# Short-conv/S5 block on eight cores: where two small tables are queued, where three jobs stand on TensorE, and when a buffer is given back

## The chip, the cores and the metric

The kernel runs on all 8 cores of one Trainium2 chip, the same program on each, with no exchange between them. Its time is the device time of the slowest core, in microseconds. All tensors are float32; some of the products are made from numbers split into a rounded part and a remainder.

## What is computed

```python
h = RMSNorm_pre(x)                                   # x: 512 tokens of 2048
b, c, v, z_conv, u, z_ssm = split(h @ w_in)          # six parts of 1024 columns
y_conv = b * causal_dwconv3(c * v) * silu(z_conv)
y_ssm  = s5(u) ; y = gelu(y) ; y = y * sigmoid(y @ w_glu + b_glu)
y_ssm  = y * silu(z_ssm)
out = x + RMSNorm_post(concat(y_conv, y_ssm) @ w_out)
```

s5 is a diagonal complex recurrence over time: 64 groups of 16 channels with 64 states each. Its input matrix B and output matrix C are small tables of 0.5 MB each (both parts, real and imaginary).

## The kernel before, in words

Each core makes 64 output tokens. It holds a window of all 512 tokens (`xs`), since the recurrence needs u of every earlier token; all other projections are made for the core's own 64 tokens, two more of them for the convolution's halo.

**The stream of units.** The weights come as 136 units of 128x1024 floats (512 KB), in one order that is written out by hand. A unit named "u" holds four row tiles of the columns of one quarter of u: 16 units, at the places `U_AT` of the stream, four for each quarter. The others are 16 units each of "c", "v", "b", "zc" and "zs", 8 of "g" (w_glu) at `G_AT`, and 32 of "out" (w_out). TensorE takes them in that order. An ordinary unit is two 64x512 products (L1031), one of "c" and "v" four 32x512 products and two for the halo (L1076, L1080). A u unit is 48 products of 128x256 (L1046): 32 with the rounded weights `w_hi`, 16 with the remainder `w_lo`. `w_hi` has three buffers; ScalarE fills them (`rounded`, L557 to L563, steps ("hi", n) of its order), VectorE then makes `w_lo` (L808).

**Buffers and loads.** `w_raw` is a ring of 9 buffers, and 11 more lie in the region of `hx` and come free with the last u units. SP (the sync engine's queue) issues every load: `load(i)` waits until the unit that last used the buffer is done (L378) and starts the transfer (L379). The eight pieces of `xs`, 512 KB each, are issued in the same queue at the places `X_AT` (L384). ScalarE starts the transfers of B (`b_nat`, L544) and C (`c_nat`, L546) in its own queue, ahead of its work on pieces 3 and 5 of `xs`.

**Jobs.** Between units TensorE does small jobs, placed by `_JOBS`: a tuple (after, what, which, slot) puts a job behind a step of the stream (a u unit counts four steps, any other unit one). "bT" transposes the padded B table (L1141), "sums" adds up the squares for the norm (L1124), "lam", "v" and "bu" (L1164, L1176, L1102) build the state's inputs, "y" applies C to the states of a quarter (L1185), "halo" and "turn" (L1152, L1147) bring finished rows into the layout of the gates.

**The other engines' orders.** `DVE_ORDER` and `ACT_ORDER` are written by hand too. At the start ScalarE rounds the pieces of `xs` (L548), squares them (L555), makes the two sines (`angles`, L536), pads B (`pad`, L656) and rounds the first u units. VectorE makes `h_own` and `h_halo` (("own", g), L802 and L803), the remainders (L738), the sums of squares, then the norms, the C table multiplied out (L766 to L772), and from there on the recurrence, quarter by quarter, in eight pieces each (L846 to L896). GpSimd makes the tables of powers (L479 to L525) from 50 us to 185 us of the span and nothing after that.

**The end.** The last 16 units are of "out" with `mix_low`, which needs y of the last quarter, gelu, the "g" product and a sigmoid. Then ScalarE squares the two halves of the result (L681), TensorE adds the rows over both halves of the partitions (L1198), VectorE multiplies the second half by the gain (L959) and makes the mean (L997), ScalarE takes the root (L721), and VectorE makes its reciprocal, one step of refinement and the output (L1001 to L1007).

Of the kernel before, what the change touches and what calls it, by code (L numbers as in the profile page):

```python
# [103 lines left out]
X_AT = {0: 0, 1: 2, 2: 2, 3: 6, 4: 7, 5: 7, 6: 10, 7: 11}  # L104
B_LOAD_AT = 3
# [10 lines left out]
    (19, "bT", 0, 0), (19, "bT", 1, 1), (21, "sums", 0, 0), (22, "bT", 2, 1), (22, "bT", 3, 0), (25, "rows", 0, 1),  # L116
    (29, "uT", 0, 0), (38, "halo", 0, 1), (38, "turn", "c", 0), (45, "lam", (0, 0), 2), (45, "lam", (0, 1), 1),
    (45, "lam", (0, 2), 0), (46, "lam", (0, 3), 2), (49, "v", (0, 0), 1), (49, "v", (0, 1), 0), (53, "bu", 0, -1),
    (61, "lam", (1, 0), 0), (61, "lam", (1, 1), 1), (61, "lam", (1, 2), 2), (62, "lam", (1, 3), 0),
    (67, "v", (1, 0), 1), (67, "v", (1, 1), 2), (67, "y", 0, 0), (67, "uT", 1, 3), (67, "halo", 1, 1),  # L120
    (67, "turn", "v", 2), (91, "bu", 1, -1), (94, "lam", (2, 0), 0), (94, "lam", (2, 1), 1), (94, "lam", (2, 2), 2),
# [1162 lines left out]
```

## Time and profile before

| | us |
|---|---|
| median of 3 runs | 301.98 |
| the three runs | 297.47, 302.04, 301.98 |
| the profiled execution | 297.49 |
| its span, slowest core (7) | 295.7 |
| spans of all cores | 290.5 to 295.7 |
| TensorE busy, core 7 | 261.9 (89%) |
| moved from memory, core 7 | 78.66 MB, mean 266 GB/s |

A span runs from a core's first to its last instruction; the profiled execution's own time is 1.8 us longer than the longest span. All times of the rows below count from the start of the core's span. Every row is of core 7 where no other core is named. A line number such as L1046 is one of the code above.

### The profile page before, as it was taken

Reading aid. Unit: us, or ns where it says so; the run is one execution under the profiler, and the core shown is the slowest. Engines: PE = TensorE matmul, PEld = TensorE weight load, DVE = VectorE, ACT = ScalarE, POOL = GpSimd, SP = SyncE. Lnnn points to the kernel's source line nnn. Section 1 sums busy time; section 2 is a strip of 40 time slices with the busy share of each in tenths; the row PEclk is TensorE's granted clock in tenths of the full one; section 3 lists DMA queues with packets and bytes.
Section 4 is the critical chain, followed back from the end, with each engine's and each line's share of the span. In section 5 each row is a group of like instructions: output and inputs, shape, how many; then the busy total and the mean of one; then the engine's idle time right before and its main releaser. Section 6 shows DMA issues by size and latency. Waiting matters only on the chain.

```text
span 295.7 us, 5492 instructions; the slowest of 8 cores (290.5 to 295.7 us)
## 1 busy us (share of the span) xinstructions
PE 261.9 (89%) x2168; PEld 163.1 (55%) x2168; DVE 163.7 (55%) x262; ACT 85.9 (29%) x139; POOL 153.9 (52%) x325
## 2 busy tenths in 40 slices
PE   0599895999999999999999996999999998966980
PEld 0186562758574765767663942755979753322330
DVE  0577655499610099749960995305993119931013
ACT  0855649431322110561002202426300231003011
POOL 0488888899999999999997299000000000000000
PEclk9999996999999999999999998999999999967997
DMA  6999999748669949699899999999989999999933
GB/s 141 301 326 312 305 326 349 239 111 251 189 218 243 278 109 226 204 234 290 234 241 313 314 294 293 328 325 308 325 228 309 334 342 265 370 313 330 318 134 72
DMA packets 21962, 78.66 MB, mean 266 GB/s; under 512 B 2608, under 2 KB 2736, under 8 KB 21936
## 3 DMA queue, kind: packets, MB, share of 16 engines
q1 hardware_dynamic: 21360, 77.08, 85.4%
q10 hardware_dynamic: 576, 1.23, 1.3%
q8 instruction: 17, 0.28, 0.4%
q14 instruction: 9, 0.07, 0.1%
HBM read 77.78 MB, written 0.52 MB: 265 GB/s over the span
## 4 chain that ended last, share of the span: by engine, by line
PE 67%; DVE 13%; DMA 13%; ACT 3%; issue 2%; DVEq 0%; SPq 0%; ACTq 0%
PE psum L1046 26%; PE psum L1031 18%; PE psum L1076 8%; DMA xs<-window 7%; DMA w_raw<-weights 6%; PE psum L1080 5%; PE psum L1176 3%; DVE by_sin L890 2%; PE psum L1164 2%; DVE state L892 2%; DVE state L886 2%; PE psum L1141 1%; PE psum L1185 1%; DVE prod L852 1%; DVE state L874 1%
## 5 line engine op out<-in xcount | busy, mean ns | idle before, releaser
L1046 PEld LDWEIGHTS psum<-w_hi,hx 128*128 128x128 f32 x512 | 63.2, 193 | 11.1 <-issue 5.8
L1046 PE MATMUL psum<-w_hi,hx 128*128 128x256 f32 x512 | 67.2, 288 | 1.5 <-ACT w_hi L563 1.5
L1076 PE MATMUL psum<-w_raw,h_own 128*32 128x512 f32 x256 | 44.0, 635 | 10.6 <-DMA w_raw<-weights 10.6
L808 DVE TENSOR_TENSOR w_lo<-w_raw,w_hi 128x1024 fp32r<-128x1024 f32 x16 | 21.2, 1333 | 46.4 <-ACT w_hi L563 46.3
L1031 PE MATMUL psum<-w_raw,h_own 128*64 128x512 f32 x192 | 45.3, 617 | 0.0
L1046 PE MATMUL psum<-w_lo,hx 128*128 128x256 f32 x256 | 33.5, 283 | 0.0
L1080 PE MATMUL psum<-w_raw,h_halo 128*32 128x512 f32 x128 | 33.1, 624 | 0.0
L1046 PEld LDWEIGHTS psum<-w_lo,hx 128*128 128x128 f32 x256 | 31.9, 192 | 0.0
L852 DVE TENSOR_TENSOR prod<-v_sb,b_nat 128x512 f32<-128x512 f32 x16 | 17.5, 1133 | 19.7 <-ACT v_sb L636 18.0
L563 ACT ACTIVATE w_hi<-w_raw 128x1024 fp32r<-128x1024 f32 x16 | 16.9, 1057 | 38.5 <-DMA w_raw<-weights 34.4
L1031 PEld LDWEIGHTS psum<-w_raw,h_own 128*64 128x64 f32 x192 | 13.2, 140 | 24.6 <-issue 23.6
L1076 PEld LDWEIGHTS psum<-w_raw,h_own 128*32 128x32 f32 x256 | 9.2, 112 | 23.4 <-issue 12.0
L1031 PE MATMUL psum<-w_raw,mix_low 128*64 128x512 f32 x64 | 15.6, 649 | 2.3 <-DVE mix_low L955 2.3
L628 ACT ACTIVATE lam_t<-psum 128x512 f32<-128x512 f32 x16 | 8.6, 600 | 27.4 <-PE psum L1164 27.3
L1031 PE MATMUL psum<-w_raw,mix_top 128*64 128x512 f32 x64 | 15.8, 636 | 0.7 <-DVE u_own L734 0.7
L738 DVE SCALAR_TENSOR_TENSOR hx<-xs,par,hx 128x512 fp32r<-128x512 f32 x16 | 11.5, 757 | 6.7 <-ACT hx L548 6.7
L1080 PEld LDWEIGHTS psum<-w_raw,h_halo 128*32 128x32 f32 x128 | 7.9, 116 | 13.0 <-issue 12.9
L421 POOL TENSOR_TENSOR cross<-turn 128x16 f32<-128x16 f32 (+5 forms) x24 | 14.6, 607 | 0.0
L427 POOL TENSOR_SCALAR prep<-prep 128x32 f32<-128x32 f32 x27 | 12.7, 472 | 2.3
L548 ACT ACTIVATE hx<-xs,par 128x512 fp32r<-128x512 f32 x16 | 10.7, 717 | 8.9 <-DMA xs<-window 8.9
L420 POOL TENSOR_TENSOR turn<-turn 128x16 f32<-128x16 f32 (+5 forms) x24 | 13.3, 554 | 0.0
L1031 PEld LDWEIGHTS psum<-w_raw,mix_low 128*64 128x64 f32 x64 | 5.4, 150 | 11.8 <-issue 11.8
(181 smaller groups left out, 374.4 us busy)
## 6 DMA issues: line engine op xcount, KB each, us to landing
w_raw<-weights SPq DMA_DIRECT2D x136, 512.0 KB, 10.4
xs<-window SPq DMA_DIRECT2D x8, 512.0 KB, 16.3
b_nat<-b_in ACTq DMA_DIRECT2D x1, 512.0 KB, 9.6
c_nat<-c_in ACTq DMA_DIRECT2D x1, 512.0 KB, 9.0
x_res<-own SPq DMA_DIRECT2D x1, 512.0 KB, 15.4
g_post<-norm_post_g SPq DMA_DIRECT2D x2, 256.0 KB, 15.6
result<-x_res SPq DMA_DIRECT2D x4, 128.0 KB, 2.4
par<-small ACTq DMA_DIRECT2D x1, 171.0 KB, 9.8
```

What stands on the lines that cost most here:

```text
L420: tt(dst, src, on_both(by[:, 0, :], m), mult)
L421: link(tt(cross[:, :, :, 0:m], src, on_both(by[:, 1, :], m), mult))
L427: return pool.tensor_scalar(out_, in_, s1, None, op0)
L548: act.activation(hx[:, k, 0, :], xs[:, k, :], ACT.Copy, scale=col("g_pre", k)).then_inc(h_hi_ready, 1)
L563: act.activation(w_hi[n % HI][:, :], w_raw[BUFFER[i]][:, :], ACT.Copy).then_inc(w_hi_ready, 1)
L738: return dve.scalar_tensor_tensor(out=out_, in0=in0, scalar=scalar, in1=in1, op0=op0, op1=op1)
L808: tt(w_lo[BUFFER[i]][:, :], w_raw[BUFFER[i]][:, :], w_hi[n % HI][:, :].bitcast(F32), sub).then_inc(w_lo_ready, 1)
L852: ins = tt(prod[:, :, :, half, :], v_sb[:, half, :, :, :], by, mult)
L1031: ins = pe.matmul(psum[h * OWN:(h + 1) * OWN, bank, :], left, raw[:, h * N:(h + 1) * N], start=first, stop=last)
L1046: ins = pe.matmul(psum[:, U_BANK + t // 2, t % 2 * UN:(t % 2 + 1) * UN], hx[:, k, h_part, t * P:(t + 1) * P], (lo if w_part else hi)[:, c ...
L1076: pe.matmul(psum[at:at + QTOK, bank, :], h_own[:, k, q * QTOK:(q + 1) * QTOK], raw[:, h * N:(h + 1) * N], start=k == 0, stop=k == KT - 1)
L1080: ins = pe.matmul(psum[at:at + QTOK, HALO_BANK[n], :], h_halo[:, k, :], raw[:, h * N:(h + 1) * N], start=k < 2, stop=k >= KT - 2)
```

## The change

Eight edits:

1. B and C are loaded in SP's queue, B right behind unit 12, C right behind unit 20, and no more in ScalarE's. Piece 5 of `xs` goes one unit later, behind unit 7.
2. VectorE makes the `own` rows of pieces 1 and 3 ahead of the first two remainders of weights.
3. ScalarE fills `decay` for the first quarter ahead of ("hi", 4) and of taking u, not behind it.
4. The job "y" of the second quarter stands two steps later, at 107.
5. The last three u units stand one place earlier in the stream, so one more unit of "zs" comes after them; "y" of the last quarter goes from step 163 to 161 and "turn g" from 167 to 166.
6. A semaphore `w_hi_read` is raised inside a u unit, at the last product that reads `w_hi`; ScalarE waits for it and for `w_lo`, not for the end of the whole unit.
7. ScalarE takes a square root whose result nobody reads ahead of its wait for the last unit, so that the root's table is in place.
8. VectorE makes mean and variance first and multiplies the second half by the gain behind them.

```diff
-U_AT = (1, 5, 8, 13, 18, 23, 31, 38, 47, 52, 63, 77, 88, 92, 93, 94)
+U_AT = (1, 5, 8, 13, 18, 23, 31, 38, 47, 52, 63, 77, 88, 91, 92, 93)
...
-X_AT = {0: 0, 1: 2, 2: 2, 3: 6, 4: 7, 5: 7, 6: 10, 7: 11}
-B_LOAD_AT = 3
+X_AT = {0: 0, 1: 2, 2: 2, 3: 6, 4: 7, 5: 8, 6: 10, 7: 11}
+TABLES_AT = (12, 20)
...
-    (94, "lam", (2, 3), 3), (94, "turn", "b", 0), (105, "y", 1, 1), (109, "turn", "zc", 2), (119, "v", (2, 0), 3),
+    (107, "y", 1, 1),
...
             load(i)
+            if i == TABLES_AT[0]:
+                sp.dma_start(b_nat[:, :, :, :], b_in).then_inc(b_loaded, 16)
+            if i == TABLES_AT[1]:
+                sp.dma_start(c_nat[:, :, :, :], c_in).then_inc(c_loaded, 16)
...
-            if g == B_LOAD_AT:
-                act.dma_start(b_nat[:, :, :, :], b_in).then_inc(b_loaded, 16)
-            if g == B_LOAD_AT + 2:
-                act.dma_start(c_nat[:, :, :, :], c_in).then_inc(c_loaded, 16)
...
             if n >= HI:
-                act.wait_ge(units_done, U_AT[n - HI] + 1)
+                act.wait_ge(w_hi_read, n - HI + 1)
+                act.wait_ge(w_lo_ready, n - HI + 1)
...
+        act.activation(fin[:, 3:4], stats[:, 1, 0:1], ACT.Sqrt)
         act.wait_ge(units_done, UNITS)
...
-        dve.wait_ge(z_squared, 2)
-        link(gained(1))
...
         ts(mean, mean, 1.0 / D, mult, EPS, add).then_inc(out_mean, 1)
+        dve.wait_ge(z_squared, 2)
+        gained(1)
...
+                    if (h_part, c, t) == (1, UQ - 1, NTILE - 1):
+                        ins.then_inc(w_hi_read, 1)
```

How the instructions stand on SP's queue at the start, before (a unit's load is `w_raw<-weights`, a piece of the window `xs<-window`):

```order
12 L379 DMA w_raw7_56<-weights 128x1024
13 L379 DMA w_raw8_57<-weights 128x1024
14 L379 DMA w_raw0_49<-weights 128x1024
15 L384 DMA xs_103<-window 128x1024
16 L379 DMA w_raw1_50<-weights 128x1024
17 L384 DMA xs_103<-window 128x1024
18 L379 DMA w_raw2_51<-weights 128x1024
19 L379 DMA w_raw3_52<-weights 128x1024
20 L379 DMA w_raw4_53<-weights 128x1024
```

and after:

```order
14 L419 DMA w_raw8_57<-weights 128x1024
15 L419 DMA w_raw0_49<-weights 128x1024
16 L424 DMA xs_103<-window 128x1024
17 L419 DMA w_raw1_50<-weights 128x1024
18 L424 DMA xs_103<-window 128x1024
19 L419 DMA w_raw2_51<-weights 128x1024
20 L419 DMA w_raw3_52<-weights 128x1024
21 L427 DMA b_nat_133<-b_in 128x1024
22 L419 DMA w_raw4_53<-weights 128x1024
```

B now stands three transfers behind the last piece of `xs` (units 11 and 12, then B itself), in a queue where before there was none of it.

How the job "y" of the second quarter (L1185, L1229 in the changed file) stands on TensorE between the units of "zc", before:

```order
144 L1031 MATMUL psum<-w_raw0_49,h_own_100 64x512 x2
145 L1185 MATMUL psum<-state_125,c_all_138 32x64 x16
146 L1031 MATMUL psum<-w_raw1_50,h_own_100 64x512 x2
147 L1031 MATMUL psum<-w_raw2_51,h_own_100 64x512 x2
148 L1031 MATMUL psum<-w_raw3_52,h_own_100 64x512 x2
```

and after:

```order
144 L1073 MATMUL psum<-w_raw0_49,h_own_100 64x512 x2
145 L1073 MATMUL psum<-w_raw1_50,h_own_100 64x512 x2
146 L1073 MATMUL psum<-w_raw2_51,h_own_100 64x512 x2
147 L1229 MATMUL psum<-state_125,c_all_138 32x64 x16
148 L1073 MATMUL psum<-w_raw3_52,h_own_100 64x512 x2
```

Two units now run ahead of the job that waits for the state.

VectorE's last steps, before:

```order
195 L959 TENSOR_TENSOR z_gained<-psum,g_post 128x512 x2
196 L997 TENSOR_REDUCE fin<-psum 128x1
197 L735 TENSOR_SCALAR fin<-fin 128x1
198 L1001 RECIPROCAL fin<-fin 128x1
```

and after:

```order
195 L1001 TENSOR_TENSOR z_gained<-psum,g_post 128x512
196 L1037 TENSOR_REDUCE fin<-psum 128x1
197 L777 TENSOR_SCALAR fin<-fin 128x1
198 L1001 TENSOR_TENSOR z_gained<-psum,g_post 128x512
199 L1043 RECIPROCAL fin<-fin 128x1
```

The second multiplication by the gain has moved from ahead of the mean to between the mean and the reciprocal, on the same engine.

## Rows read from the trace of the kernel before

**Rows 1.** The page's first line.
```profile
span 295.7 us, 5492 instructions; the slowest of 8 cores (290.5 to 295.7 us)
```

**Rows 2.** Spans and mean granted clock of the cores.
```profile
core 3: 295.2 us, clock 0.976
```

**Rows 3.** Core 3, chain of waits at its end: start, duration, what.
```profile
268.30 17.28 DMA w_raw<-weights
...
285.63 1.10 PE psum L1031 x4
...
287.46 1.28 ACT L721
```

**Rows 4.** Core 3, timeline: start, duration, engine, line, operation, idle before.
```profile
283.14 1.08 PE L1031 MATMUL psum<-w_raw,mix_low 128*64 128x512 f32 x4 [0.20 <-DMA w_raw<-weights]
```

**Rows 5.** Stretches: length, busy per engine, granted clock, DMA share, GB/s.
```profile
23.00:42.00 19.00, 18.05 (x152) 13.41 (x144) 13.49 (x24) 9.56 (x15) 16.17 (x35) 1.00 1.00 313
...
54.00:142.00 88.00, 88.00 (x862) 59.54 (x864) 55.71 (x72) 24.32 (x43) 83.56 (x153) 1.00 0.76 216
...
157.00:285.00 128.00, 117.72 (x936) 69.94 (x934) 64.91 (x94) 27.74 (x44) 19.97 (x31) 0.95 0.97 310
```

**Rows 6.** Chain of waits at the start.
```profile
21.16 20.83 DMA xs<-window
...
53.98 0.98 PE psum L1124 x8
```

**Rows 7.** Timeline of ScalarE and TensorE at the start.
```profile
42.08 1.34 ACT L548 ACTIVATE hx<-xs,par 128x512 fp32r<-128x512 f32 x2 [2.47 <-DMA xs<-window]
...
46.03 1.32 ACT L656 ACTIVATE b_pad<-b_nat,par 128x512 f32<-128x512 f32 x2
...
47.49 1.94 PE L1141 MATMUL psum<-par,b_pad 128*128 128x128 f32 x8 [3.83 <-ACT b_pad L656]
```

**Rows 8.** DMA issues: B on the page; then SP's queue and a unit's time to landing.
```profile
b_nat<-b_in ACTq DMA_DIRECT2D x1, 512.0 KB, 9.6
...
22.66 3.75 SPq L379 DMA_DIRECT2D w_raw<-weights  x3
...
DMA to landing us min/median/max: 3.7/10.4/22.2
```

**Rows 9.** Stretches as in rows 5, of core 7, then of core 1.
```profile
46.00:49.40 3.40, 1.91 (x12) 1.61 (x14) 2.35 (x5) 3.14 (x6) 2.90 (x7) 0.54 1.01 360
...
46.00:49.40 3.40, 1.89 (x12) 1.40 (x16) 2.41 (x5) 3.14 (x6) 1.74 (x4) 0.78 0.99 346
```

**Rows 10.** Timeline where the first rows of "c" are turned.
```profile
77.48 1.34 ACT L666 ACTIVATE c_all<-c_nat,par 128x512 f32<-128x512 f32 x2 [6.60 <-DVE c_nat L772]
...
80.27 0.95 PE L1152 MATMUL psum<-par,halo_c 128*128 128x4 f32 x8
```

**Rows 11.** Waits of TensorE from 157 to 262 us: total, times, longest.
```profile
PE psum L1185 <- DVE state L738: 4.3, 2, 2.5
...
PE psum L1031 <- DVE u_own L734: 0.7, 1, 0.7
```

**Rows 12.** Timeline behind the last quarter's y.
```profile
262.23 3.68 PE L1031 MATMUL psum<-w_raw,y 128*64 128x512 f32 x8 [1.02 <-ACT y L710]
...
271.66 15.59 PE L1031 MATMUL psum<-w_raw,mix_low 128*64 128x512 f32 x64 [2.26 <-DVE mix_low L955]
```

**Rows 13.** Timeline of the last steps.
```profile
288.01 0.69 DVE L959 TENSOR_TENSOR z_gained<-psum,g_post 128x512 f32<-128x512 f32 x1 [6.10 <-ACT z_scratch L681]
...
288.03 0.28 PE L1198 MATMUL psum<-fin,par 128*64 128x2 f32 x4 [0.78 <-ACT z_scratch L681]
288.73 0.16 DVE L997 TENSOR_REDUCE fin<-psum 128x1 f32<-128x2 f32 x1
288.93 0.15 DVE L735 TENSOR_SCALAR fin<-fin 128x1 f32<-128x1 f32 x1
...
289.52 0.16 DVE L1001 RECIPROCAL fin<-fin 128x1 f32<-128x1 f32 x1 [0.44 <-ACT fin L721]
```

More of the change, by code:

```diff
@@ L115 @@
 _JOBS = [
[L116 to L121, printed above, removed]
[5 rows of a table removed]
+    (19, "bT", 0, 0),
+    (19, "bT", 1, 1),
+    (21, "sums", 0, 0),
+    (22, "bT", 2, 1),
+    (22, "bT", 3, 0),
+    (25, "rows", 0, 1),
+    (29, "uT", 0, 0),
+    (38, "halo", 0, 1),
+    (38, "turn", "c", 0),
+    (45, "lam", (0, 0), 2),
+    (45, "lam", (0, 1), 1),
+    (45, "lam", (0, 2), 0),
+    (46, "lam", (0, 3), 2),
+    (49, "v", (0, 0), 1),
+    (49, "v", (0, 1), 0),
+    (53, "bu", 0, -1),
+    (61, "lam", (1, 0), 0),
+    (61, "lam", (1, 1), 1),
+    (61, "lam", (1, 2), 2),
+    (62, "lam", (1, 3), 0),
+    (67, "v", (1, 0), 1),
+    (67, "v", (1, 1), 2),
+    (67, "y", 0, 0),
+    (67, "uT", 1, 3),
+    (67, "halo", 1, 1),
+    (67, "turn", "v", 2),
+    (91, "bu", 1, -1),
+    (94, "lam", (2, 0), 0),
+    (94, "lam", (2, 1), 1),
+    (94, "lam", (2, 2), 2),
+    (94, "lam", (2, 3), 3),
+    (94, "turn", "b", 0),
+    (107, "y", 1, 1),
+    (109, "turn", "zc", 2),
+    (119, "v", (2, 0), 3),
+    (119, "v", (2, 1), 0),
+    (119, "uT", 2, 1),
+    (119, "lam", (3, 0), 2),
+    (119, "lam", (3, 1), 3),
+    (119, "lam", (3, 2), 0),
+    (119, "lam", (3, 3), 1),
+    (123, "bu", 2, -1),
+    (136, "y", 2, 0),
+    (147, "v", (3, 0), 1),
+    (147, "v", (3, 1), 2),
+    (147, "uT", 3, 3),
+    (147, "turn", "zs", 0),
+    (150, "bu", 3, -1),
+    (161, "y", 3, 0),
+    (166, "turn", "g", 1),
 ]
@@ L138 @@
 DVE_ORDER = (
-    ("own", 0), ("rest", 0), ("sum", 0), ("lo", 0), ("own", 1), ("rest", 1), ("sum", 1), ("rest", 2), ("own", 2),
-    ("sum", 2), ("lo", 1), ("own", 3), ("rest", 3), ("sum", 3), ("rest", 4), ("own", 4), ("rest", 5), ("sum", 4),
+    ("own", 0), ("rest", 0), ("sum", 0), ("own", 1), ("lo", 0), ("rest", 1), ("sum", 1), ("rest", 2), ("own", 2),
+    ("sum", 2), ("own", 3), ("lo", 1), ("rest", 3), ("sum", 3), ("rest", 4), ("own", 4), ("rest", 5), ("sum", 4),
     ("lo", 2), ("own", 5), ("sum", 5), ("rest", 6), ("own", 6), ("rest", 7), ("sum", 6), ("own", 7), ("sum", 7),
@@ L156 @@
     ("round", 7), ("angles", 0), ("square", 6), ("pad", 0), ("square", 7), ("hi", 3), ("bT", 0), ("bT", 1),
-    ("pad", 1), ("root", 0), ("bT", 2), ("bT", 3), ("hi", 4), ("u", 0), ("decay", 0), ("hi", 5), ("uT", 0),
+    ("pad", 1), ("root", 0), ("bT", 2), ("bT", 3), ("decay", 0), ("hi", 4), ("u", 0), ("hi", 5), ("uT", 0),
     ("cpad", 0), ("chunk", 0), ("halo", 0), ("turn", "c"), ("hi", 6), ("lam", (0, 0)), ("lam", (0, 1)),
@@ L329, in build @@
     w_loaded = [sem(f"w_loaded{s}") for s in range(RAW)]
+    w_hi_read = sem("w_hi_read")
     w_hi_ready, w_lo_ready, units_done = sem("w_hi_ready"), sem("w_lo_ready"), sem("units_done")
```

4 rows, old and new, of the table _JOBS are left out of this document.

## The prediction, made before the changed kernel ran

> **What bounds the kernel now.** I read the spans first, then the chain of waits of two cores, then the stretches, then the timelines at the places of the edits.
>
> The profiled execution took 297.49 us, 1.8 us more than the longest span [rows 1]; my sum is made against it. It equals the fastest of the three runs shown. The other two stand 4.5 us higher, so the median, 301.98, is one of those; the range allows for the same lift.
>
> The page shows core 7 and a chain of TensorE work to the end. That misleads, and the reader should look at a second core. Core 3 is only 0.5 us shorter [rows 2]. Its chain ends on one transfer: the last weights, issued 17.3 us before they land at 285.6, then one unit of 1.1 us, then the closing steps [rows 3]. Before each of its last units TensorE waits for weights [rows 4]. So the end is set by the stream of transfers. The stretches say from where on: from 157 to 285 us the DMA share is 0.97 at 310 GB/s, from 54 to 142 us it is 0.76 at 216 GB/s while TensorE is busy all 88.00 us of 88.00 [rows 5]. This makes three stages. Until about 54 us transfers and the start-up chain bound it. From 54 to about 150 us TensorE does, and loads go out as it frees buffers. From there on bytes do: some 76 units' worth of 0.524 MB (128 us at 310 GB/s), 1.69 us each. A gain in the first two stages starts the third earlier and counts in full. A gain of TensorE inside the third counts for nothing, as long as the queue stays filled.
>
> **Edit 1, the tables' queue.** The start-up chain runs over the transfers of xs until 42.0 [rows 6]. ScalarE waits for the last piece, rounds it at 42.08, loads the sines' table, squares, and pads B at 46.03; TensorE waits 3.83 us for that and begins "bT" at 47.49 [rows 7]. Both tables move from ahead of this piece to behind it. At 313 GB/s [rows 5] one 0.524 MB transfer is 1.67 us, so the last piece lands 3.35 us earlier, at 38.6. The padding would then be due 4.0 us later, at 42.7. But B now stands behind units 11 and 12 in the same queue: three transfers of 1.67 us after 38.6 is 43.7. So B becomes the last thing waited for, by 1.0 us. Padding at 43.8, "bT" at 45.2 in place of 47.49: **2.2 us** gained. Piece 5 behind unit 7 changes nothing there, since two units still stand behind it before anything waits. C now lands near 57 (behind unit 20); the finished C table is first wanted at 77.48 [rows 10], 20 us later, so it is covered.
>
> Bounds of B's arrival: SP issues it behind the three loads of 22.66 to 26.4 [rows 8], after the first two of them, near 23.9. A transfer from SP took 3.7 to 22.2 us to land [rows 8], so 27.6 to 46.1. In the first case the padding is due at 42.7 and 3.35 us are gained, in the second 0.1. I take 43.7 since the queue is drained in order at a known rate.
>
> B issued in ScalarE's queue landed in 9.6 us, while loads issued by SP at that time took up to 22.2 [rows 8]: a table in a queue of its own went past those that waited. The Trainium skill (DMA: Bandwidth & Descriptors, "Queues, rings and completion order") says that each DMA engine takes turns between the queues that have work. By it the moved table loses its turn and waits behind all that SP issued before; that is the fourth rival below.
>
> **The clock behind it.** While TensorE waited, its granted clock fell: 0.54 of full speed in core 7 from 46 to 49.4, and 0.78 in core 1 [rows 9], that is partly at 1.2 GHz in place of 2.4. The "sums" job comes at 53.98 [rows 6], 6.5 us behind "bT"; at the full clock I estimate 3.6: half of the 1.94 us of "bT" [rows 7] and two units of 1.3. Edit 1 shortens the wait from 3.83 to some 2.9 us (unit 8 lands earlier too, so TensorE gets to its wait about 1 us earlier). Whether that keeps the clock up is not shown. Between 0.5 us lost and 2.9 us gained I take nothing: a wait of nearly the same length stands at the same place.
>
> **Does it reach 150 us?** GpSimd's tables do not move, and TensorE meets its first ones with room. The tight place is the turning of "c" at 80.27, for which ScalarE first copies the C table from 77.48, released by VectorE [rows 10]. ScalarE needs about 2.5 us from there, so the room is 0.3 us. But VectorE's chain begins with the norms, which hang on "sums", so it moves along. Cost 0; edit 3 takes 0.6 us from ScalarE's work behind u. Edit 2 and edit 6 shorten waits of engines that TensorE does not wait for in this stage: 0.
>
> **Edits 4 and 5.** TensorE waits for the state twice, 4.3 us in all, the longest 2.5 [rows 11]. Two units now stand ahead of the first; one alone is 1.1 us [rows 3], back to back 0.9, so 1.7 us of it is filled. The wait of 0.7 us for the last u [rows 11] is filled by the unit that now follows. Of the waits behind the last y, 1.02 and 2.26 us [rows 12], about 1.9 us is filled. This is 4.3 us of TensorE's time, all within the stage bound by bytes: **0 us** on core 3 and its like. On core 7, which ran behind its transfers at the end, it takes away the 0.5 us by which its last unit ended behind core 3's (271.66 + 15.59 = 287.25 [rows 12] against 286.73 [rows 3]). Nothing that SP waits for comes later.
>
> **Edits 7 and 8.** The root's table load takes 1.28 us [rows 3] and leaves the path. What is late next is VectorE. Before, the row product ends at 288.31, the multiplication by the gain runs 288.01 to 288.70, the mean follows at 288.73 and 288.93, and the reciprocal comes at 289.52 [rows 13]. After, the mean can begin at 288.34 and end 0.35 us later, at 288.69; the multiplication (0.69 us) now stands there, and the reciprocal follows at 289.42. **0.1 us** is gained, not 1.28: the load had been hidden by the same multiplication. The cover of the new load is the wait of some 6 us for the last unit.
>
> The Trainium skill (ScalarE: Activation LUTs, "What ACT_TABLE_LOAD costs") gives 1283 ns for the load and about 1380 ns of drain with it. The load agrees with the row; a drain is not seen, and VectorE's wait of 0.44 us before the reciprocal caps the gain of either. If the full 2.66 us lay on the path, the sum would be 2.6 us lower.
>
> **Sum.** Core 3: 295.2 - 2.2 - 0.1 = 292.9. Core 7: 295.7 - 2.2 - 0.1 - 0.5 = 292.9. With 1.8 us around the span: **294.7 us**, 0.9% faster.
>
> **Rivals.**
> - *The clock stays up.* The wait at "bT" is shorter, and core 1 against core 7 shows that a little decides it [rows 9]. Against: the wait is still near 3 us. Some 2.4 us more: 292.3.
> - *Every filled wait pays,* as it would if the transfers were not the bound: for it, core 7's own chain is TensorE to the end; against, rows 3 to 5. 297.5 - 2.2 - 4.3 - 0.1 = 290.9.
> - *The gain is given back at 80 us:* VectorE makes the C table no earlier, since something that doesn't move with TensorE (GpSimd beside it) slows it there; for it, ScalarE waited 6.60 us for that table and only 0.3 us is left to TensorE [rows 10]; against, the chain starts with the norms. TensorE then waits there for what it had won: 297.4, only the end's 0.1 gained. The change would then not do what it says.
> - *Slower: B comes too late.* If B lands behind everything queued with it, at the place where unit 13 did before (47.4), padding begins 1.4 us later than now, and the longer wait holds the half clock for 1.7 us of work more: 297.5 + 1.4 + 1.7 = 300.6. It decides from a landing of B after 45.9 on. Against: the rate of 313 GB/s in order.
>
> **How the numbers follow.** Forecast 0.5, clock kept 0.2, every wait pays 0.1, given back 0.12, B too late 0.08. The range takes in the early B with the clock kept (297.5 - 3.35 - 2.9 - 0.1 = 291.2) at its low end, and at its high end the forecast lifted by the 4.5 us between the runs of before (299.2): 291.3 to 299.3. The forecast's own range is 293.5 to 296. A measurement of this kernel can tell about 2%, 6 us. Faster by more, below 291.5, needs the second rival or the first with an early B: 0.18. Slower by more has only a small part of the last rival: 0.04. Within 2%: 0.78.
>
> **What would show it.** Right: the last piece of xs is rounded near 38.7 and B padded near 43.8 with ScalarE waiting for B by about 1 us; "sums" near 51.8; busy TensorE from 52 to 149; DMA share 0.97 behind that, and the last unit of most cores waiting for weights, near 283; waits for the state at the second y gone with the end unmoved; the reciprocal 1.4 us behind the last square, not 0.3. Wrong: TensorE never waiting for weights in the last 20 us; "bT" later than 46; a wait of over 1 us at L1152 near 78.

## The result

| | before | changed |
|---|---|---|
| median | 298.12 us (16 runs, 297.16 to 312.3) | 295.39 us (16 runs, 292.94 to 311.89) |
| profiled execution | 297.49 us | 295.63 us |
| spans of the cores in it | 290.5 to 295.7 us | 285.7 to 293.8 us |

The ratio is 0.9901, with a 95% interval of 0.9877 to 0.9924: about 1% faster, which is within 2%. Some executions of either kernel take 1.4 to 6.5% longer than its fastest, most of them with a low granted clock on one die; the ratios leave these out, but the profiled executions of e1_tables and e3_tail are of this kind (on cores 6 and 7, behind the issue of unit 61).

### The profile page after: what moved, and what is told of

It is laid out like the page before. It is cut to its first block, busy times and chain, and to the rows that moved or that the text cites. A ratio compares the mean times of both kernels' runs of the same rounds, so it can differ in the third digit from the quotient of the medians.

```text
span 293.8 us, 5490 instructions; the slowest of 8 cores (285.7 to 293.8 us)
## 1 busy us (share of the span) xinstructions
PE 257.7 (88%) x2168; PEld 160.0 (54%) x2168; DVE 161.7 (55%) x262; ACT 85.6 (29%) x140; POOL 152.7 (52%) x325
## 4 chain that ended last, share of the span: by engine, by line
PE 66%; DMA 23%; DVE 6%; ACT 1%; issue 1%; SPq 1%; DVEq 0%
PE psum L1088 28%; DMA w_raw<-weights 15%; PE psum L1073 14%; PE psum L1120 9%; DMA b_nat<-b_in 7%; PE psum L1124 5%; PE psum L1208 3%; PE psum L1220 3%; PE psum L1185 1%; DVE prod L894 1%; DVE halves L896 1%; DVE state L928 1%; PE psum L1146 1%; ACT w_hi L604 1%; PE psum L1191 1%
## 5 line engine op out<-in xcount | busy, mean ns | idle before, releaser
L1120 PE MATMUL psum<-w_raw,h_own 128*32 128x512 f32 x256 | 43.0, 627 | 9.7 <-DMA w_raw<-weights 9.7
L1073 PE MATMUL psum<-w_raw,h_own 128*64 128x512 f32 x192 | 44.1, 599 | 1.2 <-DMA w_raw<-weights 1.2
L1124 PE MATMUL psum<-w_raw,h_halo 128*32 128x512 f32 x128 | 31.9, 607 | 0.0
L1073 PEld LDWEIGHTS psum<-w_raw,h_own 128*64 128x64 f32 x192 | 12.6, 136 | 25.0 <-issue 20.9
L894 DVE TENSOR_TENSOR prod<-v_sb,b_nat 128x512 f32<-128x512 f32 x16 | 15.0, 980 | 19.1 <-ACT v_sb L677 17.1
L471 POOL TENSOR_SCALAR prep<-prep 128x32 f32<-128x32 f32 x27 | 13.6, 504 | 2.3
L465 POOL TENSOR_TENSOR cross<-turn 128x16 f32<-128x16 f32 (+5 forms) x24 | 13.7, 570 | 0.0
L1073 PEld LDWEIGHTS psum<-w_raw,mix_low 128*64 128x64 f32 x64 | 4.5, 136 | 15.2 <-DMA w_raw<-weights 9.1
```

The lines of the kernel that those rows point to most:

```text
L465: link(tt(cross[:, :, :, 0:m], src, on_both(by[:, 1, :], m), mult))
L471: return pool.tensor_scalar(out_, in_, s1, None, op0)
L894: ins = tt(prod[:, :, :, half, :], v_sb[:, half, :, :, :], by, mult)
L1073: ins = pe.matmul(psum[h * OWN:(h + 1) * OWN, bank, :], left, raw[:, h * N:(h + 1) * N], start=first, stop=last)
L1120: pe.matmul(psum[at:at + QTOK, bank, :], h_own[:, k, q * QTOK:(q + 1) * QTOK], raw[:, h * N:(h + 1) * N], start=k == 0, stop=k == KT - 1)
L1124: ins = pe.matmul(psum[at:at + QTOK, HALO_BANK[n], :], h_halo[:, k, :], raw[:, h * N:(h + 1) * N], start=k < 2, stop=k >= KT - 2)
```

## The profile after

The page's first line answers to [rows 1], and the list of cores to [rows 2]:

```profile
span 293.8 us, 5490 instructions; the slowest of 8 cores (285.7 to 293.8 us)
```

```profile
core 6: 293.8 us, clock 0.981
```

The slowest core is now core 6. Eight microseconds lie between the cores (five before), so the slowest core alone says little. Where I could I compare means over the eight cores.

The chain of waits of core 6 (start, duration, what), which answers to [rows 3, 6]:

```profile
23.82 21.56 DMA b_nat<-b_in
46.88 1.77 PE psum L1185 x8
...
53.27 1.54 PE psum L1088 x12
...
265.95 18.56 DMA w_raw<-weights
```

The start-up chain now runs over B and no longer over the pieces of `xs`. The end still hangs on the last weights. The stretches of core 6 (columns as in [rows 5]) show the same three stages:

```profile
23.00:39.00 16.00, 14.44 (x116) 11.43 (x113) 13.01 (x24) 9.80 (x16) 13.81 (x28) 1.00 1.00 311
54.00:142.00 88.00, 88.00 (x855) 58.40 (x855) 56.06 (x76) 24.10 (x43) 83.60 (x153) 1.00 0.75 224
157.00:283.00 126.00, 113.36 (x928) 67.48 (x924) 64.95 (x94) 29.20 (x46) 19.10 (x30) 0.99 0.97 312
```

The rates are those of before: 312 GB/s at a share of 0.97 against 310. The timeline of the last unit of core 6, with its wait for weights as in [rows 4]:

```profile
284.56 1.08 PE L1073 MATMUL psum<-w_raw,mix_low 128*64 128x512 f32 x4 [0.19 <-DMA w_raw<-weights]
```

At the start, the timeline of core 6 answers to [rows 7] (start, duration, engine, line, operation, in brackets the idle time and what ended it):

```profile
39.55 1.34 ACT L588 ACTIVATE hx<-xs,par 128x512 fp32r<-128x512 f32 x2 [2.49 <-DMA xs<-window]
...
45.41 1.33 ACT L697 ACTIVATE b_pad<-b_nat,par 128x512 f32<-128x512 f32 x2 [1.81 <-DMA b_nat<-b_in]
...
46.88 1.77 PE L1185 MATMUL psum<-par,b_pad 128*128 128x128 f32 x8 [3.96 <-ACT b_pad L697]
48.58 1.94 PE L1120 MATMUL psum<-w_raw,h_own 128*32 128x512 f32 x8
```

ScalarE is through with the last piece 2.5 us earlier than in [rows 7], and then idles 1.81 us for B. TensorE waits about as long as core 7 did (3.96 us against 3.83), and its next unit still runs at half speed: 1.94 us for eight products. In core 5 the wait was 2.90 us and the clock stayed up:

```profile
45.55 1.06 PE L1185 MATMUL psum<-par,b_pad 128*128 128x128 f32 x8 [2.90 <-ACT b_pad L697]
46.55 1.07 PE L1120 MATMUL psum<-w_raw,h_own 128*32 128x512 f32 x8
```

The granted clock (the third number from the end) says the same, for core 6 and then for core 5, as in [rows 9]:

```profile
46.00:52.00 6.00, 5.12 (x32) 2.22 (x32) 2.61 (x3) 5.98 (x10) 3.89 (x17) 0.72 0.91 322
```

```profile
46.00:49.40 3.40, 3.40 (x31) 1.23 (x30) 2.61 (x3) 3.40 (x6) 3.13 (x10) 1.00 0.99 341
```

At the place of [rows 10], in core 6, the C table is copied 2.5 us earlier than it was in core 7, and "c" is turned 1.7 us earlier, with no wait of TensorE:

```profile
74.93 1.33 ACT L707 ACTIVATE c_all<-c_nat,par 128x512 f32<-128x512 f32 x2 [5.92 <-DVE c_nat L814]
...
78.58 0.95 PE L1196 MATMUL psum<-par,halo_c 128*128 128x4 f32 x8
```

The moved jobs, in core 3: the waits of TensorE from 157 to 262 us as in [rows 11], then the timeline of the unit ahead of the second y, of the second and of the last y:

```profile
PE psum L1229 <- DVE state L780: 3.5, 1, 3.5
PE psum L1088 <- ACT w_hi L604: 2.7, 2, 1.4
PE psum L1073 <- DMA w_raw<-weights: 1.5, 1, 1.5
```

```profile
179.38 1.08 PE L1073 MATMUL psum<-w_raw,h_own 128*64 128x512 f32 x4 [1.50 <-DMA w_raw<-weights]
180.39 0.69 PE L1229 MATMUL psum<-state,c_all 128*32 128x64 f32 x32
...
258.46 1.10 PE L1229 MATMUL psum<-state,c_all 128*32 128x64 f32 x32 [3.46 <-DVE state L780]
259.50 3.68 PE L1073 MATMUL psum<-w_raw,mix_top 128*64 128x512 f32 x8
262.97 2.60 PE L1073 MATMUL psum<-w_raw,y 128*64 128x512 f32 x8
...
269.28 6.23 PE L1073 MATMUL psum<-w_raw,mix_low 128*64 128x512 f32 x28 [1.25 <-DVE mix_low L997]
```

On this core the second y no longer waits (2.5 us before), but the unit ahead of it now waits 1.50 us for its weights. In core 2, which doesn't wait for weights there, a part of the wait is left:

```profile
177.69 0.69 PE L1229 MATMUL psum<-state,c_all 128*32 128x64 f32 x32 [0.74 <-DVE state L780]
```

The last y, put two units earlier, waits longer (3.46 us; 1.75 before), and behind that wait core 3 runs at half clock: the next eight products take 3.68 us. Core 7 had the same 3.68 us before the change, behind the short wait [rows 12]. Over the cores, three of eight ran at half clock behind the last y before, and seven of eight do now. The last stretch of "out" begins at 269.28; before, in the same core, at 269.25. On this core nothing is left there of the start's gain.

The last steps, in core 6, as in [rows 13]:

```profile
285.68 0.60 ACT L722 ACTIVATE z_scratch<-psum 128x512 f32<-128x512 f32 x1 [9.11 <-PE psum L1073]
...
286.75 0.16 DVE L1037 TENSOR_REDUCE fin<-psum 128x1 f32<-128x2 f32 x1 [10.90 <-PE psum L1242]
286.95 0.15 DVE L777 TENSOR_SCALAR fin<-fin 128x1 f32<-128x1 f32 x1
287.02 0.68 DVE L1001 TENSOR_TENSOR z_gained<-psum,g_post 128x512 f32<-128x512 f32 x1
...
287.62 0.15 DVE L1043 RECIPROCAL fin<-fin 128x1 f32<-128x1 f32 x1
```

## Where the time went, over all cores

These are means over the eight cores of each profiled execution, in microseconds from the start of the span, worked out from landings of transfers and from the first instruction of a unit or job, its weight load included, which begins some 0.03 us ahead of the product that a timeline shows. The load of unit 61 is issued when TensorE frees its buffer, so it marks the end of the stage that TensorE bounds. Kernels with one letter ran on one chip, and no letter stands where the chip isn't known; chips differ by up to 1.5 us in when the pieces of `xs` are in, so compare within a letter first. The experiments are explained in the next section.

| kernel | chip | last `xs` in | B in | "bT" | "sums" | unit 13 | unit 61 issued | ratio to before, 95% interval |
|---|---|---|---|---|---|---|---|---|
| before | | 42.4 | 32.7 | 47.90 | 53.62 | 54.51 | 151.3 | 1 |
| changed | | 39.0 | 44.6 | 46.05 | 51.17 | 52.06 | 148.8 | 0.9901, 0.9877 to 0.9924 |
| e1_tables | a | 38.9 | 44.1 | 45.76 | 50.43 | 51.32 | 148.1 | 0.9936, 0.9893 to 0.9979 |
| e2_jobs | a | 41.9 | 32.6 | 47.36 | 53.29 | 54.17 | 150.9 | 0.9948, 0.9909 to 0.9988 |
| e8_late_b | a | 38.6 | 50.0 | 51.46 | 57.31 | 58.20 | 155.0 | 1.0100, 1.0060 to 1.0139 |
| e7b_both | a | 38.8 | 40.5 | 46.28 | 47.63 | 48.51 | 145.3 | 0.9766, 0.9711 to 0.9821 |
| e3_tail | b | 40.8 | 32.0 | 46.26 | 51.60 | 52.49 | 149.3 | 0.9985, 0.9956 to 1.0013 |
| e4_half_old_jobs | b | 37.6 | 43.0 | 44.45 | 49.19 | 50.08 | 146.8 | 0.9783, 0.9715 to 0.9850 |
| e5_half_all | b | 37.4 | 43.1 | 44.62 | 49.93 | 50.82 | 147.6 | 0.9760, 0.9711 to 0.9809 |
| e6_b_behind_x | b | 37.5 | 39.4 | 43.00 | 47.01 | 47.90 | 144.7 | 0.9769, 0.9736 to 0.9801 |
| e7_bT_later | c | 38.9 | 44.2 | 45.78 | 48.16 | 49.10 | 147.0 | 0.9802, 0.9752 to 0.9851 |
| e9_orders | c | 42.2 | 32.7 | 47.68 | 53.06 | 53.95 | 150.7 | 1.0014, 0.9981 to 1.0047 |
| e10_root_only | c | 41.9 | 32.3 | 47.34 | 52.18 | 53.07 | 149.8 | one execution only |
| e11_y_back | d | 38.9 | 40.5 | 44.35 | 48.72 | 49.60 | 146.4 | 0.9816, 0.9776 to 0.9856 |

Three things stand in it. "bT" moved by 1.9 us and "sums" by 2.4 with the change. From unit 13 to unit 61 every row but that of e7 has 96.7 to 96.9 us: what is won or lost by unit 13 is passed on whole to unit 61. And B lands behind the last piece by 1.9 us (e6, next in the queue), 5.6 us (changed, two units between) and 11.4 us (e8, six between): some 1.6 to 1.9 us for each transfer of 0.524 MB, in the order of issue.

## The experiments

**e1_tables.** The kernel before with edit 1 alone:

```diff
-X_AT = {0: 0, 1: 2, 2: 2, 3: 6, 4: 7, 5: 7, 6: 10, 7: 11}
-B_LOAD_AT = 3
+X_AT = {0: 0, 1: 2, 2: 2, 3: 6, 4: 7, 5: 8, 6: 10, 7: 11}
+TABLES_AT = (12, 20)
```

> The kernel before with the tables' queue alone changed (B and C issued by SP behind units 12 and 20, piece 5 behind unit 7). Theory, that this one edit is the whole gain: "bT" begins about 2.0 us earlier and the run is 2.0 to 2.5 us shorter than before, ratio 0.992 to 0.993. Rival, that the jobs' places or the tail carry most: less than 1 us, ratio 0.997 or more. Rival, given back at 80 us: "bT" 2 us earlier, unit 61 issued no earlier, ratio 1.000.

Measured: ratio 0.9936, 1.9 us less. Against e2, which has the old queues on the same chip, "bT" is 1.6 us earlier and unit 61 2.8. By these values the edit carries about two thirds of the whole, but the interval leaves room for 0.6 to 3.2 us, so the timed runs alone shut out neither "all of it" nor "less than 1 us"; the earlier "bT" speaks against the second. Nothing was given back at 80 us: no core waits at the turning of "c", and unit 61 is earlier.

**e2_jobs.** The kernel before with edits 4 and 5 alone:

```diff
-U_AT = (1, 5, 8, 13, 18, 23, 31, 38, 47, 52, 63, 77, 88, 92, 93, 94)
+U_AT = (1, 5, 8, 13, 18, 23, 31, 38, 47, 52, 63, 77, 88, 91, 92, 93)
-    (105, "y", 1, 1)
+    (107, "y", 1, 1)
-    (163, "y", 3, 0), (167, "turn", "g", 1)
+    (161, "y", 3, 0), (166, "turn", "g", 1)
```

> The kernel before with only the jobs' places changed (second-quarter y two steps on, last units of u a step forward, last y and last turning forward). Theory, bytes set the end: TensorE's waits for the state at the second y shrink by 3 to 4 us, its waits for weights grow by as much, and the time stays within 0.5 us of before, ratio 0.998 to 1.001. Rival, every filled wait pays: 4.3 us shorter, ratio 0.986.

Measured: 0.9948, between the two expectations. "Every filled wait pays" (0.986) is refuted. The interval, 0.9909 to 0.9988, leaves out no change as well, but only just: the jobs were worth 1.5 us, with 0.4 to 2.7 possible. The profiled execution shows less. In the mean of the cores the wait at the second y falls from 2.40 us before to 0.22, while the waits for weights from 157 us on grow from 1.3 to 2.2 us and the wait at the last y grows by 1.7. From the issue of unit 61 to the start of the last unit it is 132.6 us, against 132.9 before. This is the forecast's mechanism, a filled wait that comes back as a wait for weights; how far it goes in the timed runs stays open.

**e4_half_old_jobs and e5_half_all.** To see what the jobs are worth with the bytes out of the way, 54 units are loaded by half, and the other half of the buffer keeps what an earlier unit left; e4 has the old places of the jobs as well (the lines of e2, reversed).

```diff
-            sp.dma_start(w_raw[BUFFER[i]][:, :], weights[i]).then_inc(w_loaded[BUFFER[i]], 16)
+            last = max((j for j in range(i) if BUFFER[j] == BUFFER[i]), default=U_AT[0])
+            n = N if i >= 58 and unit_of(i)[0] != "u" and unit_of(last)[0] != "u" else UW
+            sp.dma_start(w_raw[BUFFER[i]][:, 0:n], weights[i][:, 0:n]).then_inc(w_loaded[BUFFER[i]], 16)
```

> The kernel after the change, but with the jobs' places of before (second-quarter y, last units of u, last y and last turning), and with 54 of the units from 58 on loaded by half (512 of 1024 columns): 14.2 MB less of weights, the other half of those buffers holds what an earlier unit left. Theory, bytes set the end of the kernel as it is: with fewer of them TensorE's waits for weights from 157 us on go, and the run is 4 to 7 us shorter than with all bytes (295), near 289. Rival, TensorE's own chain sets the end: under 1 us shorter.

> The kernel after the change with all of its edits, and with the same 54 units loaded by half (14.2 MB less). To be compared with e4_half_old_jobs, which differs in the jobs' places alone. Theory, the moved jobs save TensorE 3 to 4 us that the bytes hide: with fewer bytes they show, and this one is 2.5 to 4 us shorter than e4_half_old_jobs. Rival, the moved jobs save TensorE nothing (a wait moves to another place): the two are within 1 us.

Measured: 0.9783 and 0.9760. So 14.2 MB less, which is 45 us of transfers at 312 GB/s, shortens the changed kernel by 1.4% only (0.9760 against 0.9901, about 4 us). No core waits for weights in its last 20 us any more: TensorE's own chain lies that close behind the bytes. The timelines of core 0, of e4 and then of e5, show the last y and behind it the last 16 units (64 products), without a stop for weights:

```profile
253.57 0.69 PE L1231 MATMUL psum<-state,c_all 128*32 128x64 f32 x32 [1.74 <-DVE state L782]
255.28 1.94 PE L1075 MATMUL psum<-w_raw,y 128*64 128x512 f32 x8 [1.02 <-ACT y L753]
257.02 1.92 PE L1075 MATMUL psum<-w_raw,mix_top 128*64 128x512 f32 x8
261.79 13.95 PE L1075 MATMUL psum<-w_raw,mix_low 128*64 128x512 f32 x64 [2.26 <-DVE mix_low L999]
```

```profile
252.34 0.69 PE L1231 MATMUL psum<-state,c_all 128*32 128x64 f32 x32 [3.46 <-DVE state L782]
252.96 3.23 PE L1075 MATMUL psum<-w_raw,mix_top 128*64 128x512 f32 x8
255.97 2.34 PE L1075 MATMUL psum<-w_raw,y 128*64 128x512 f32 x8
...
262.02 13.95 PE L1075 MATMUL psum<-w_raw,mix_low 128*64 128x512 f32 x64 [1.25 <-DVE mix_low L999]
```

In e4 the last y, its answer and "mix_low" are waited for by 1.74, 1.02 and 2.26 us, 5.0 in all; in e5, with two units moved from ahead of y to behind it, by 3.46, 0 and 1.25, 4.7 in all. The place is worth 0.3 us, and the two groups of eight products behind the longer wait run at half clock for a part: 3.23 and 2.34 us in place of 1.92 and 1.94, so this core loses 1.7 us. The short wait doesn't always spare the clock: two of the eight cores of e4 run at half clock there, six of e5, and in the mean e5 loses 0.9 us. From the issue of unit 61 to the start of the last unit the means are 128.7 us (e4) and 126.4 (e5), so the jobs save TensorE 2.3 us, 1.7 of it at the second y (2.47 us of waiting in the mean, then 0.79); the timed ratios differ by 0.2%, 0.7 us, which the intervals don't separate. My expectation of 2.5 to 4 us between the two missed: in the traces the saving is there, but smaller, and the timed runs don't rule out the rival, under 1 us.

**e8_late_b.** The changed kernel with B behind unit 16: `TABLES_AT = (16, 20)`.

> The kernel after the change with B issued behind unit 16 in place of unit 12, four transfers later. Theory, that B's landing sets the start of "bT" and that the start is passed on to the end in full: B lands 4 x 1.67 = 6.7 us later, "bT" begins 6 to 7 us later than after the change, the end comes 6 to 9 us later (the more the longer the low clock holds), that is slower than before by 1.0 to 2%. Rival, that slack between the start-up and the stage bound by bytes absorbs a late start: the end moves by under 3 us, so that the run is at or below the time of before.

Measured: 1.0100, 2.0% over the changed kernel, or 5.9 us. B lands 5.4 us later in the mean, "bT" begins 5.4 later, unit 61 is issued 6.2 later. The timeline of core 3:

```profile
49.54 1.33 ACT L697 ACTIVATE b_pad<-b_nat,par 128x512 f32<-128x512 f32 x2 [6.79 <-DMA b_nat<-b_in]
...
51.02 1.94 PE L1185 MATMUL psum<-par,b_pad 128*128 128x128 f32 x8 [8.49 <-ACT b_pad L697]
```

The delay is passed on to the end, with no slack on the way. It also measures the rival "B comes too late": edit 1 would have lost by this mechanism, had B been put a few places further back.

**e6_b_behind_x.** The changed kernel with B right behind the last piece of `xs`, ahead of units 11 and 12: `TABLES_AT = (11, 20)`, and `load(i)` stands behind the two tables' lines.

> The kernel after the change with B issued right behind the last piece of xs, ahead of units 11 and 12; "bT" at its old place. Theory, B is waited for by some 4 us (ScalarE) and the padding is next behind it: B lands 2 to 4 us earlier, the padding is then held by ScalarE's own rounding and squaring, "bT" begins 1 to 2 us earlier than after the change, and the run is 1 to 2 us shorter than it (ratio to before near 0.985). Rival, the gain of the run with both edits comes from the jobs' two steps alone: "bT" earlier by under 0.5 us, the run as long as after the change, ratio 0.990.

Measured: 0.9769, 1.3% under the changed kernel, more than I expected; by the two intervals 0.9 to 1.7%. Against e4 and e5 on the same chip, which start as the changed kernel does, "bT" is 1.5 us earlier and "sums" 2.6. The extra 1.0 us is the clock: "sums" follows "bT" by 3.8 to 4.2 us on seven of eight cores, against three of eight in e4 and one in e5. These 2.6 us are 0.9%; the rest of the 1.3% the traces don't account for. Core 3, timeline and the stretch from 46 to 54 us:

```profile
42.28 1.32 ACT L697 ACTIVATE b_pad<-b_nat,par 128x512 f32<-128x512 f32 x2
43.75 1.07 PE L1185 MATMUL psum<-par,b_pad 128*128 128x128 f32 x8 [1.41 <-ACT b_pad L697]
```

```profile
46.00:54.00 8.00, 8.00 (x71) 6.83 (x64) 5.38 (x21) 6.95 (x11) 6.97 (x29) 1.00 1.00 328
```

ScalarE no longer waits for B, and TensorE waits 1.41 us.

**e7b_both and e7_bT_later.** The other way to take TensorE's wait out is to put units 11 and 12 into it. e7 is the changed kernel with this alone, e7b has it together with the place of B of e6.

```diff
-    (19, "bT", 0, 0),
-    (19, "bT", 1, 1),
+    (21, "bT", 0, 0),
+    (21, "bT", 1, 1),
```

> The kernel after the change with B issued right behind the last piece of xs (ahead of units 11 and 12) and the first two "bT" jobs two steps later, so that units 11 and 12 stand in TensorE's wait. Theory, that the start-up chain bounds the end: B lands 1 to 3 us earlier, TensorE's wait falls from some 3 us to about 1 or less, the granted clock stays up, unit 61 is issued 2 to 4 us earlier than after the change and the run is 2 to 4 us shorter than it, ratio to before 0.977 to 0.983. Rival, that the start-up no longer bounds once the edit is in (the bytes do from the start): under 0.5 us, ratio to before 0.990.

> The kernel after the change with the first two "bT" jobs two steps later, so that TensorE computes units 11 and 12 ahead of them; B stays behind unit 12. After the change "bT" waits 2.7 to 4.1 us and "sums" comes 3.8 to 6.6 us behind it. Theory, what costs is TensorE's idle time and the low clock behind it, not B's landing by itself: the two units fill the wait, B's table is ready at 46 as before, and unit 13 starts 2.5 to 3.5 us earlier than after the change, ratio to before 0.977 to 0.981, as with B moved. Rival, B's landing counts: the jobs wait all the same behind the two units, unit 13 starts under 1 us earlier, ratio 0.987 to 0.990.

Measured: 0.9766 and 0.9802 (0.9752 to 0.9851). Within the intervals either remedy alone brings as much as both together. In e7 unit 13 starts at 49.10 in the mean, 3.0 us ahead of the changed kernel, with B landing hardly earlier (44.2). In core 3 the waits are short:

```profile
45.23 1.07 PE L1185 MATMUL psum<-par,b_pad 128*128 128x128 f32 x8 [0.51 <-ACT b_pad L697]
47.72 1.02 PE L1168 MATMUL psum<-par,square_sum 128*128 128x2 f32 x8 [1.43 <-DVE square_sum L830]
```

Six of its cores still lose 1.2 to 1.6 us between unit 13 and unit 61. In core 7 it is the clock again, soon behind those waits: the next "bT" takes 1.91 us in place of 1.03 to 1.07.

```profile
51.07 1.91 PE L1185 MATMUL psum<-par,b_pad 128*128 128x128 f32 x8
```

**e3_tail and e10_root_only.** The kernel before with edits 7 and 8, and with edit 7 alone:

```diff
+        act.activation(fin[:, 3:4], stats[:, 1, 0:1], ACT.Sqrt)
         act.wait_ge(units_done, UNITS)
...
-        dve.wait_ge(z_squared, 2)
-        link(gained(1))
         mean, root, inv, x_ = (fin[:, c:c + 1] for c in (4, 5, 6, 7))
         dve.wait_ge(rows_summed, 1)
         link(dve.tensor_reduce(mean, psum[:, JOB_BANK[2], 0:2], AXES.X, add))
         ts(mean, mean, 1.0 / D, mult, EPS, add).then_inc(out_mean, 1)
+        dve.wait_ge(z_squared, 2)
+        gained(1)
```

> The kernel before with the tail alone changed (the root's table loaded ahead of the wait for the last unit; the mean ahead of the multiplication by the gain). Theory, the multiplication had hidden most of the load: from the start of the last square to the reciprocal 1.94 us in place of 2.24, 0.3 us less at the end, ratio 0.999, the same within the measurement. Rival, the load of 1.28 us had lain on the path: 1.0 us or less from square to reciprocal and a ratio of 0.996.

> The kernel before with the root's table load alone moved ahead of the wait for the last unit; the multiplication by the gain stays ahead of the mean. Theory, the multiplication and the mean then set the reciprocal: 0.1 to 0.2 us from the start of the last square to the reciprocal saved (2.24 becomes 2.05 to 2.15), and the order of the two, not the load, gives the rest of the 0.3 us. Rival, the load alone gives it: 1.94, or less.

Measured in e3: ratio 0.9985 (0.9956 to 1.0013), and from the start of the last square to the reciprocal 1.94 us, timeline of core 3:

```profile
279.96 0.60 ACT L681 ACTIVATE z_scratch<-psum 128x512 f32<-128x512 f32 x1 [5.75 <-PE psum L1032]
...
281.90 0.15 DVE L1002 RECIPROCAL fin<-fin 128x1 f32<-128x1 f32 x1
```

In e10, with the load moved and the order kept, it is 2.06 us (one execution, whose total says nothing at this size):

```profile
282.87 0.60 ACT L681 ACTIVATE z_scratch<-psum 128x512 f32<-128x512 f32 x1 [6.28 <-PE psum L1032]
...
284.93 0.16 DVE L1002 RECIPROCAL fin<-fin 128x1 f32<-128x1 f32 x1 [0.27 <-ACT fin L722]
```

Before, it is 289.52 [rows 13] less the start of the last square in the timeline of core 7, or 2.24 us:

```profile
287.28 0.60 ACT L681 ACTIVATE z_scratch<-psum 128x512 f32<-128x512 f32 x1 [6.17 <-PE psum L1031]
```

All eight cores of each kernel agree within 0.02 us. So the load gives 0.18 us and the order, once the load is moved, 0.12: 0.3 us in all.

**e9_orders.** The kernel before with edits 2, 3 and 6 alone (in `DVE_ORDER` ("own", 1) and ("own", 3) ahead of ("lo", 0) and ("lo", 1), in `ACT_ORDER` ("decay", 0) ahead of ("hi", 4), and the semaphore `w_hi_read`):

```diff
-                act.wait_ge(units_done, U_AT[n - HI] + 1)
+                act.wait_ge(w_hi_read, n - HI + 1)
+                act.wait_ge(w_lo_ready, n - HI + 1)
```

> The kernel before with only VectorE's order, ScalarE's order and the give-back of w_hi changed. Theory, they shorten waits of engines that TensorE does not wait for: the same time as before, ratio 0.998 to 1.002, unit 61 issued at the same place. Rival, they cost what is missing between the single edits (0.9936 for the tables, 0.9948 for the jobs) and the whole (0.9901): ratio 1.001 to 1.004 and unit 61 issued later by 0.3 us or more.

Measured: 1.0014 (0.9981 to 1.0047). They neither gain nor lose anything that this can tell. Whether they cost the 0.3% that lie between the product of the single edits (0.9936 x 0.9948 x 0.9985 = 0.987) and the whole (0.990) stays open; the intervals overlap.

**e11_y_back.** e6 with the last y and the last turning at their old places:

```diff
-    (161, "y", 3, 0),
-    (166, "turn", "g", 1),
+    (163, "y", 3, 0),
+    (167, "turn", "g", 1),
```

> The kernel of e6_b_behind_x with the last y and the last turning back at their places of before (after units 163 and 167 of the table, not 161 and 166). In the kernel after the change TensorE waits 3.46 us for the state at the last y, 1.75 before it, and runs up to 10 matmuls at half clock behind the longer wait. Theory, the bytes set the end there: the wait is 1.75 again, the clock stays up behind it, and the end does not move, ratio to before 0.975 to 0.979 as without this edit. Rival, TensorE's own chain sets the end in this faster kernel: the time regained from the half clock shows, 1 to 2.5 us, ratio 0.969 to 0.973.

Measured: 0.9816 (0.9776 to 0.9856), not below e6: the 1 to 2.5 us of the rival don't show. The interval overlaps that of e6, but the value lies 0.5% above e6's, on another chip, where "bT" was 1.4 us later than in e6; that difference I can't assign. The wait came out as expected on all cores, the clock on three of eight only. Timelines of core 3, where it stayed up, and of core 0, where the same wait is followed by the half clock:

```profile
256.63 0.69 PE L1229 MATMUL psum<-state,c_all 128*32 128x64 f32 x32 [1.75 <-DVE state L780]
258.35 1.94 PE L1073 MATMUL psum<-w_raw,y 128*64 128x512 f32 x8 [1.02 <-ACT y L751]
```

```profile
257.71 3.19 PE L1073 MATMUL psum<-w_raw,y 128*64 128x512 f32 x8 [1.02 <-ACT y L751]
```

Five cores take 3.1 to 3.6 us for these eight products. So this run did not take the half clock away, and what that would give is not measured.

## Why the prediction came out where it did

The predicted 294.7 us stands beside a measured median of 295.39, and the predicted gain of 0.9% beside 0.99%. The total came out closer than its terms did.

- *The stages, and what passes from one to the next.* Borne out. The span from unit 13 to unit 61 is 96.7 us after and 96.8 before, and e8, which delays B alone, passes its delay to the end (5.9 us for 5.4). The last unit waits for weights on six of eight cores, before and after; on cores 3 and 5 of the changed kernel TensorE never waits for them in its last 20 us, which was my sign of an error, so there its own chain sets the end.
- *Edit 1, 2.2 us.* Right in kind, a little too large. The last piece is in at 39.0 (38.6 forecast) and B at 44.6 (43.7), so ScalarE waits 1.8 us in core 6, not 1.0, and "bT" begins at 46.05 in the mean, not 45.2: 1.9 us gained, 1.2 in core 6. Five cores were beyond the 46.0 that I had named as the sign of an error in this step (46.03 to 46.85). What I had reckoned short is the distance of B behind the last piece: 5.6 us for three transfers, not 5.1. My late bound for B, 46.1, was mis-summed too: by the same steps it loses some 0.2 us and doesn't gain 0.1. The rule of the Trainium skill (DMA: Bandwidth & Descriptors, "Queues, rings and completion order") that engines take turns between queues fits: B took 9.6 us in its own queue [rows 8], and now lands in its turn among SP's transfers, 21.56 us after its issue. But losing its turn did not make the kernel slower than before, as the fourth rival had it; e8, with B four places later, is 1.0% slower than before. Between the two ratios some two places would use up the gain, an estimate.
- *The clock, 0 us.* Not settled. The "sums" job follows "bT" by 3.8 us on cores 4 and 5 of the changed kernel and by 5.3 to 6.6 on the others; in the trace of before no core has under 5.2. In the mean this gives 0.6 us. But kernels with the old start show the short distance too: two cores of e3, one of e9 and three of e10. In core 0 of e3 the clock stays up behind a wait of 3.40 us:

```profile
46.13 1.06 PE L1142 MATMUL psum<-par,b_pad 128*128 128x128 f32 x8 [3.40 <-ACT b_pad L656]
```

  In all, 6 of 40 cores keep the clock with the old start and 10 of 32 with the new one (changed, e1, e4, e5). The means of one kernel lie from 4.8 to 5.9 us with the old start and from 4.7 to 5.3 with the new, so the 0.6 us can be chance. The wait was 3.5 us in the mean, not 2.9: I had started from core 7, whose 3.83 us was the shortest of the eight. What keeps the clock up in most cores is a shorter wait, which e6 and e7 supply.
- *80 us.* No wait there; the tables came 2.5 us earlier with the rest.
- *Edits 4 and 5, 0 us.* Right in mechanism, incomplete in its waits, and open in its size. At the second y the 1.7 us that I had put down is what the two units fill: 0.74 us of 2.45 is left on cores 2, 5 and 7. Where no more than 0.10 us is left, on cores 0, 3 and 4, the unit ahead of it waited 0.42 to 1.50 us for weights instead. From the issue of unit 61 to the start of the last unit the mean is 131.7 us after, 132.9 before and 132.6 in e2; with fewer bytes the same edits save 2.3 (e4, e5). So the bytes hide most of it. Against that, the timed runs of e2 give 1.5 us, and their interval (0.4 to 2.7) only just takes in the 0.5 us that I allowed core 7. The margin is thin, too: the bytes bound the end by about 4 us (e5 against the changed kernel), and not in every core. A DMA share of 0.97 says that the queue was full, not by how much TensorE lagged behind it. One term I had wrong: behind the last y I counted 1.9 us as filled, and 2.0 are, but I did not count that the two units leave their old place ahead of it, where the state is no earlier. That wait grew from 1.75 to 3.46 us, so 0.3 us is filled there in all, and the clock is low behind it on seven cores in place of three, which costs up to 2.4 us on one (3.68 and 2.60 us on core 3, against 1.94 and 1.92 on the same core before). The 0.5 us of core 7 were such a stretch: it ran at half clock behind its last y already before the change [rows 12], and core 3 didn't.
- *Edits 7 and 8, 0.1 us.* Right that the load had been hidden, and not worth 1.28; the size is 0.3 (e3). The multiplication begins 0.08 us before the end of the step ahead of it (287.02 against 286.95 + 0.15) and the reciprocal 0.08 before its end (287.62 against 287.70), and neither needs the other's result; I had put them end to end. The drain that the Trainium skill (ScalarE: Activation LUTs, "What ACT_TABLE_LOAD costs") adds to the load doesn't show: in core 3 before, 0.02 us lie between the read of the squares and the load of [rows 3], and 0.02 us between the load and the root.
- *Edits 2, 3 and 6, 0 us.* As forecast, as far as 0.3% can be told (e9).

So the closeness of the total is in part luck. The "bT" jobs gave 1.9 us for 2.2 and the tail 0.3 for 0.1. The clock and the jobs, put at nothing except for core 7, are left with some 0.5 us of the measured 2.7, less than the runs can divide between them, and less than e2 alone gives.

## The faster version

e6 changes one number, moves one line, and takes 0.9769 (0.9736 to 0.9801) of the time before, against 0.9901 for the change as made: about 7 us in place of 3. e7b gives the same, 0.9766. The traces account for 2.6 us of the 4 between the change and e6. What the change did to the pieces of `xs`, it had done to B in reverse: B now was the last thing waited for, and two units that nobody waited for stood ahead of it.

## What to carry to other kernels

When tables are moved into one queue with the weights, put each in the order in which the chain needs it: here two transfers ahead of B cost about 1% (0.9 by the traces, 1.3 by the timed runs), four more a further 2%. Before a gain is called hidden by transfers, take bytes away in an experiment: a queue that is 97% full can be ahead of the engine by little, here 4 of 295 us. A job that is moved ahead of its input waits for it longer, and the clock is then low more often for what follows. Before a difference of the clock between two traces is put down to an edit, look at other kernels that share the same start.

## What the runs showed of the hardware

- Idle time of TensorE could be paid twice. In e6 "bT" waited 0.92 to 1.67 us on seven cores, and "sums" followed 3.8 us behind (4.2 on one); on core 0, with 2.28 us, 5.4. In the changed kernel waits of 2.90 and 3.26 us were followed by 3.8 (cores 5 and 4), and one of 2.69 by 5.3 (core 3). In e3 waits of 3.40 and 3.62 us were followed by 3.8, in e11 waits of 1.95 and 2.04 by 5.4. So the length of the wait alone doesn't decide it.
- It does shift the odds. Behind the last y, with a wait of 1.74 us, 12 of 32 cores ran their next eight products at half clock for at least a part (before, e4, e10, e11), and with a wait of about 3.46 us 49 of 56 (changed, e2, e5, e6, e7, e7b, e8).
- The cores are served unevenly. In the changed kernel's profiled execution the time from the landing of unit 61 to that of the last unit is 123.3 to 130.0 us from core to core, for the same bytes, and the spans differ by 8 us, more than the whole gain. Which core is the slow one changed from run to run.
- Steps on VectorE overlapped by 0.08 us where the later one needs no result of the one ahead (287.02 and 287.62 in the last steps).
